# The attention branch's gate projection, moved from behind the heads to units of 128 columns between them

**Profile.** How to read it: one execution, slowest core, us unless ns; L and a number is a source line. 1 busy time by engine, 2 the same in 40 slices (tenths; PEclk the granted TensorE clock), 3 DMA queues, 4 the chain that set the end, 5 groups by cost and what they waited for, 6 DMA issues and landing times.

```text
span 2366.5 us, 34090 instructions
## 1 busy us (share of the span) xinstructions
PE 2244.9 (95%) x13330; PEld 1975.0 (83%) x13330; DVE 1516.0 (64%) x2798; ACT 974.0 (41%) x1611; POOL 34.2 (1%) x37
## 2 busy tenths in 40 slices
PE   7899999999999999999988999999989999889997
PEld 6689988789997999978866888888878989769997
DVE  6879887779888466653444533653565765556665
ACT  5554445565445444432224321222235444244342
POOL 0000000000000000000000000000000000000000
PEclk9999999999999999999979999999999999899999
DMA  5347765437774311122210333333213225305553
GB/s 184 98 140 246 242 220 175 130 116 240 235 237 150 112 54 37 45 73 77 85 44 10 97 96 94 97 98 98 90 55 89 63 64 155 104 27 176 173 179 106
DMA packets 177239, 284.62 MB, mean 120 GB/s; under 512 B 9460, under 2 KB 66932, under 8 KB 176824
## 3 DMA queue, kind: packets, MB, share of 16 engines
q1 hardware_dynamic: 174976, 276.60, 37.9%
q10 hardware_dynamic: 2104, 5.85, 0.7%
HBM read 281.37 MB, written 1.05 MB: 119 GB/s over the span
## 4 chain that ended last, share of the span: by engine, by line
PE 78%; DVE 11%; ACT 4%; DVEq 3%; issue 3%; DMA 1%; ACTq 0%; SPq 0%
PE bank L1918 22%; PE bank L1920 21%; PE bank L1919 21%; DVE WLO L933 3%; PE bank L2561 1%; PE bank L2368 1%; PE bank L2584 1%; ACT WHI L465 1%; PE bank L2307 1%; DMA RAW<-in_e_w_in 1%; PE bank L2308 1%; PE bank L2403 1%; PE bank L2390 1%; PE bank L2156 1%; ACT ARENA L858 1%
## 5 line engine op out<-in xcount | busy, mean ns | idle before, releaser
L933 DVE TENSOR_TENSOR WLO<-RAW,WHI 128x1024 fp32r<-128x1024 f32 (+2 forms) x500 | 582.1, 1171 | 516.1 <-ACT WHI L465 505.3
L465 ACT ACTIVATE WHI<-RAW 128x1024 fp32r<-128x1024 f32 (+2 forms) x500 | 506.4, 1016 | 904.3 <-PE bank L1920 870.8
L1918 PE MATMUL bank<-ATH,WHI 128*128 128x256 f32 (+1 forms) x2032 | 661.1, 325 | 10.4 <-DVE ARENA L1488 2.1
L1919 PE MATMUL bank<-ATL,WHI 128*128 128x256 f32 (+1 forms) x2032 | 653.1, 321 | 0.0
L1920 PE MATMUL bank<-ATH,WLO 128*128 128x256 f32 (+1 forms) x2032 | 652.8, 321 | 0.0
L1918 PEld LDWEIGHTS bank<-ATH,WHI 128*128 128x128 f32 x2032 | 388.3, 191 | 45.2 <-DVE WLO L933 3.4
L1919 PEld LDWEIGHTS bank<-ATL,WHI 128*128 128x128 f32 x2032 | 388.4, 191 | 28.4 <-issue 0.5
L1920 PEld LDWEIGHTS bank<-ATH,WLO 128*128 128x128 f32 x2032 | 388.1, 191 | 28.5
L1918 PE MATMUL bank<-WHI,ATH 128*128 128x512 f32 (+2 forms) x996 | 359.7, 361 | 12.2 <-DVE WLO L933 9.2
L1919 PE MATMUL bank<-WLO,ATH 128*128 128x512 f32 (+2 forms) x996 | 355.5, 357 | 0.0
L1920 PE MATMUL bank<-WHI,ATL 128*128 128x512 f32 (+2 forms) x996 | 355.3, 357 | 0.0
(11 more groups left out here) (290 smaller groups left out, 2444.1 us busy)
## 6 DMA issues: line engine op xcount, KB each, us to landing
RAW<-in_w_in SPq DMA_DIRECT2D x192, 512.0 KB, 3.7
RAW<-in_w_ff SPq DMA_DIRECT2D x128, 512.0 KB, 4.7
ARENA<-in_w_ada SPq DMA_DIRECT2D x64, 384.0 KB, 4.7
RAW<-in_o_w_in SPq DMA_DIRECT2D x24, 512.0 KB, 3.8
RAW<-in_e_w_in SPq DMA_DIRECT2D x16, 512.0 KB, 4.8
RAW<-in_w_ple_gate SPq DMA_DIRECT2D x16, 512.0 KB, 4.1
RAW<-in_w_br_gla SPq DMA_DIRECT2D x16, 512.0 KB, 3.5
RAW<-in_w_br_attn SPq DMA_DIRECT2D x16, 512.0 KB, 3.5
```

Source lines behind the costliest of these rows:

```text
L465: nc.scalar.activation(WHI[:, slot, 0:n], RAW[:, slot, 0:n], ACT.Copy).then_inc(hi_split, 1)
L933: V.tensor_tensor(WLO[:, slot, 0:n], RAW[:, slot, 0:n], WHI[:, slot, 0:n], ALU.subtract).then_inc(lo_split, 1)
L1918: mm(o, ah, bh, start=start, stop=False, skip_group_check=free)
L1919: mm(o, ah, bl, start=False, stop=False, skip_group_check=free)
```

**Timings so far.**

| what | value |
| --- | --- |
| median time | 2367.33 us (2366.81 to 2369.46) |
| the profiled execution | 2368.3 us, its span 2366.5 us, mean granted TensorE clock 0.977 |
| busy over the span | PE 95%, PEld 83%, DVE 64%, ACT 41% |
| layer 0, 1205 to 1215 us | PE 4.82 of 10 us, DVE 6.40, ACT 2.34, granted clock 0.77 |
| layer 0, 1215 to 1225 us | PE 7.22, DVE 5.44, ACT 2.72, granted clock 0.72 |
| layer 0, 1245 to 1255 us (heads) | PE 8.69, DVE 6.92, ACT 5.73, clock 1.00, DMA share 0.01 |
| layer 0, 1295 to 1305 us (za) | PE 10.00 (46 matmuls, one each 0.227 us), clock 1.00 |
| layer 1, 2060 to 2070 us | PE 6.91, DVE 6.21, ACT 1.63, granted clock 0.52 |
| layer 1, 2090 to 2100 us (heads) | PE 8.62, DVE 7.09, ACT 4.57, clock 1.00 |
| one head on the chain, layer 0 | 8.46 us (values of consecutive heads start at 1253.17 and 1261.63) |
| one head on the chain, layer 1 | 5.83 us (2073.14 and 2078.97) |
| one low part of a weight slot (DVE) | 1171 ns; one high part (ACT) 1016 ns |

**Computes.**

```python
def second_block(x, c, ctx, ...):
    for l in range(DEPTH):                      # DEPTH = 2
        ...
        pl = _split_proj(h_l @ w_in[l])         # latent, 256 x 1024 @ 1024 x 12832
        pc = _split_proj(h_c @ w_in[l])         # context
        q_l, k_l, v_l = _attn_heads(pl[4], pl[5], pl[6], q_norm_g[l], k_norm_g[l], rope)
        ...
        att_l = _sdpa_blocks(q_l, keys, vals)   # 8 heads of 128, 2 key/value heads, 512 keys
        ...
        if not last:
            att_c = _sdpa_blocks(q_c, k_c, v_c)

def _mixer_output(parts, att_o, gla_o, ...):
    z_attn, z_gla, mg = parts[7], parts[13], parts[14]
    ...
    br_b = (att_o * jax.nn.silu(z_attn)) @ w_br_attn_l      # z_attn: the gate projection that is moved
    g_a, g_b, g_c = jnp.split(jax.nn.sigmoid(mg + b_gate_l), N_BRANCH, axis=-1)
    return (g_a * br_a + g_b * br_b + g_c * br_c) @ w_out_l
```

**Modification.** The gate projection's weights are loaded as eight units of 128 columns by all 1024 rows, each filling one slot. One unit is 24 matmuls into bank 7. Unit 0 comes right behind the value product, the others between the steps of the heads by the table GATE_HALVES, unit 7 behind the last head. ScalarE copies each unit out of bank 7 (z_out) and makes the high part of the weight that follows in its slot; VectorE makes the low parts at six of its ten steps and two behind them. The sigmoids and the multiplication with the heads' output move into the stretch of the mixing gate's projection. The rotations use bank 6, which the values also use, and the first one is issued inside the value product. VectorE's order in a head changes: the store first, the division last. Rooms in SBUF move, so the mask and the decay weights are loaded again for layer 1.

```diff
...
+GATE_HALVES = {0: [(1, 0), (1, 1)], 1: [(2, 1)], 2: [(3, 0)], 3: [(3, 1)], 4: [(4, 0)], 5: [(4, 1)], 6: [(5, 0)], 7: [(5, 1)], 8: [(6, 0), (6, 1)]}
+GATE_DONE = {0: [1], 1: [2], 2: [], 3: [3], 4: [], 5: [4], 6: [], 7: [5], 8: [6, 7]}
+
 TRI_TILE, TRI_LEVEL, TRI_LAST = 0, 4 * P, 4 * P + 2 * P * (len(LEVELS) - 1)
...
             (f"k{n}", 1, [std(w, C_K, width=AKV * AD)]), (f"q{n}", 1, [std(w, C_Q + half * BLK) for half in range(2)]),
-            (f"v{n}", 1, [std(w, C_V, width=AKV * AD)]), (f"za{n}", 2, [std(w, C_ZA, BLK)]),
+            (f"v{n}", 1, [std(w, C_V, width=AKV * AD)]), (f"za{n}", 1, [[tall(w, C_ZA + (4 * q + u) * P) for u in range(SLOTS)] for q in range(2)]),
             gated("mgb", 1, io["w_br_attn_2"][layer]),
...
         ROTW = SPARE[:, :].rearrange("p (r n) -> p r n", r=2)
-        SIGA = at(15360, KC * TOK)
+        ZA = [at(a, TOK) for a in [6144 + u * TOK for u in range(4)] + [10240 + (AH + u) * TOK for u in range(2)] + [16384, 16384 + TOK]]
+        SIGA = [at(a, 4 * TOK, "p (c n) -> p c n", c=4) for a in (17408, 4096)]
+        GA = [at(a, 4 * TOK, "p (c n) -> p c n", c=4) for a in (10240, 12288)]
...
                 T.next(gemm_step, (GH + 1) * SLOTS)
-                if layer == 0:
-                    load_decay(1)
                 act.wait_ge(g_turned, (layer + 1) * GH * 2)
...
                             act.wait_ge(bt_ready, layer * 10 + 2)
+                        if j < 2 and b == 1:
+                            act.wait_ge(bt_ready, layer * 10 + 3 + j)
+                        if j == 0 and b == 1 and layer == 0:
+                            act.wait_ge(inputs_ready, 2)
+                            load_decay(1)
+                            act.dma_start(MASK, io["mask"]).then_inc(mask_in, 16)
                         if j < 2:
...
+                pieces_a = [n for n, _ in quads].index(f"za{layer}")
+                steps1 = T.now(gemm_step)
+
+                def gate_taken(u):
+
+                    act.wait_ge(gemm_step, steps1 + u + 1)
+                    nc.scalar.activation(ZA[u][:, 0:tq], bank[7][:, 0:tq], ACT.Copy).then_inc(z_out, 1)
+                    hi_unit(u % SLOTS, *order[pieces_a + u // SLOTS + 1][u % SLOTS])
+
+                gate_taken(0)
                 for n in range(AH + 1):
...
                         exps_of(n % 2)
-                segment(f"za{layer}", [4], sigmoid_z(SIGA))
-                segment(f"mgb{layer}", [4] * 4, sigmoid_g(1))
+                    for u in GATE_DONE[n]:
+                        gate_taken(u)
+                T.next(gemm_step, 2 * SLOTS)
+                act.drain()
+                for u in range(KC):
+                    nc.scalar.activation(SIGA[u // 4][:, u % 4, 0:tq], ZA[u][:, 0:tq], ACT.Sigmoid).then_inc(sig_done, 1)
+                segment(f"mgb{layer}", [4] * 4, sigmoid_g(1, GA))
...
-                def gate_blocks(room, times):
-                    for i in range(2):
-                        gate_block(i, room, lambda w: times(i, w))
-
-
-                dve.wait_ge(mask_in, 16)
+                dve.wait_ge(mask_in, 16 * (layer + 1))
                 drain()
...
-                def gated(first, then=lambda n: None):
+                def gate_a(i):
+                    w = SIGA[i][:, :, 0:tq]
+                    for c in range(4):
+                        dve.wait_ge(sig_done, T.next(sig_done))
+                        V.tensor_tensor(w[:, c, :], w[:, c, :], ZA[4 * i + c][:, 0:tq], ALU.mult)
+                        if c % 2:
+                            lo(1)
+                    drain()
+                    V.tensor_tensor(w, w, QG[:, i * 4 * TOK:(i + 1) * 4 * TOK].rearrange("p (c n) -> p c n", c=4)[:, :, 0:tq], ALU.mult)
+                    lo(1)
+                    split((BTH[:, 4 * i:4 * i + 4, 0:tq], BTL[:, 4 * i:4 * i + 4, 0:tq]), w, bt_ready)
+                    if layer == 0 and i == 0:
+                        V.memset(WD, 0.0).then_inc(inputs_ready, 1)
+                    lo(1)
+                    drain()
+
+                def gated(first, then=lambda n: None, rooms=G, gate=None):
                     def branch(n, c):
                         dve.wait_ge(bank_free[c], T.now(bank_free[c]) + 1)
-                        y, o, g = Y[:, n * 4 + c, 0:tq], bank[c][:, 0:tq], (GC if first else G)[n][:, c, 0:tq]
+                        y, o, g = Y[:, n * 4 + c, 0:tq], bank[c][:, 0:tq], rooms[n][:, c, 0:tq]
                         if first:
...
                         T.next(gemm_step, 4 * SLOTS)
-                        if first:
-                            gate_z(n)
+                        if gate:
+                            gate(n)
                         else:
...
-                gated(True)
+                gated(True, rooms=GC, gate=gate_z)
...
                     dve.wait_ge(a_rot, T.next(a_rot))
-                    V.tensor_tensor(ROTW[:, r, :], cst("sin"), bank[7][:, 0:S], ALU.mult)
+                    V.tensor_tensor(ROTW[:, r, :], cst("sin"), bank[6][:, 0:S], ALU.mult)
                     V.tensor_tensor(QS[:, r, 0:S], QS[:, r, 0:S], cst("cos"), ALU.mult)
...
                 for n in range(AH + 2):
-                    if n + 1 < AH:
-                        gain(n + 1)
-                    if 1 <= n <= AH:
-                        divide((n - 1) % 2)
-                    if n < AH:
-                        maxima(n)
                     if n >= 2:
...
                     if n + 1 < AH:
+                        gain(n + 1)
+                    if n < AH:
+                        maxima(n)
+                    if n + 1 < AH:
                         rotate((n + 1) % 2)
-                drain()
-                gate_blocks(SIGA, lambda i, w: V.tensor_tensor(
-                    w, w, QG[:, bass.ds(i * 4 * TOK, 4 * TOK)].rearrange("p (c n) -> p c n", c=4)[:, :, 0:tq], ALU.mult))
-                gated(False)
+                    if n in (0, 1, 2, 4, 6, 8):
+                        lo(1)
+                    if n < AH:
+                        divide(n % 2)
+                lo(2)
+                T.next(gemm_step, 2 * SLOTS)
+                drain()
+                gated(False, rooms=GA, gate=gate_a)
...
-            def rows_product(width, ready=None):
+            def rows_product(width, ready=None, after={}):
...
                         last.then_inc(gemm_step, 1)
+                    if slot in after:
+                        after[slot]()
...
                 query_sums()
-                rows_product(AKV * AD)
-                rotated(bank[7][:, 0:S], QS[:, 0, 0:S])
+                rows_product(AKV * AD, after={1: lambda: rotated(bank[6][:, 0:S], QS[:, 0, 0:S])})
+
+                def gate_unit(u, half):
+
+                    slot = u % SLOTS
+                    if half == 0:
+                        unit(slot)
+                        if layer or u:
+                            pe.wait_ge(z_out, layer * KC + u)
+                    for c in range(4 * half, 4 * half + 4):
+                        w = slice(c * P, (c + 1) * P)
+                        last = product(bank[7][:, 0:tq], WHI[:, slot, w], WLO[:, slot, w], ATH[:, c, 0:tq], ATL[:, c, 0:tq], c == 0, c == KC - 1)
+                    if half:
+                        last.then_inc(gemm_step, 1)
+
+                gate_unit(0, 0)
+                gate_unit(0, 1)
                 for b in bank_free[0:TT]:
...
                     pe.wait_ge(a_pt, T.next(a_pt))
-                    if hd:
-                        pe.wait_ge(a_stored, T.next(a_stored))
+                    pe.wait_ge(a_q, layer * AH + min(hd + 3, AH))
+                    if hd >= AH - 2:
+                        pe.wait_ge(a_stored, layer * AH + hd)
                     for s in range(TT):
...
                         scores(n % 2, n * AKV // AH)
+                    if n == 1:
+                        gate_unit(2, 0)
                     if n:
...
                     if n + 1 < AH:
-                        rotated(bank[7][:, 0:S], QS[:, (n + 1) % 2, 0:S])
+                        if n >= 2:
+                            pe.wait_ge(a_stored, layer * AH + n - 1)
+                        rotated(bank[6][:, 0:S], QS[:, (n + 1) % 2, 0:S])
+                    for u, half in GATE_HALVES[n]:
+                        gate_unit(u, half)
                     if n:
                         values(n - 1, (n - 1) * AKV // AH)
-                pe.wait_ge(a_stored, T.next(a_stored))
-                loop_blocks(2, lambda: cols_product(4, AT, tq))
+                gate_unit(7, 0)
+                gate_unit(7, 1)
                 gated(branch_ready())
```

More of the change, by code:

```diff
@@ L379, in mixer_kernel @@
         g_keys, g_kturned, g_kready, g_pair, g_level = (sem(n) for n in ("g_keys", "g_kturned", "g_kready", "g_pair", "g_level"))
-        g_min, g_abs, g_normed, piece_out = sem("g_min"), sem("g_abs"), sem("g_normed"), sem("piece_out")
+        g_min, g_abs, g_normed, piece_out, z_out = (sem(n) for n in ("g_min", "g_abs", "g_normed", "piece_out", "z_out"))
```

**After the run.** Faster: a run takes 1.2% less time than it did.

The changed kernel took 2342.3 us (median of 4 runs, 2334.53 to 2343.81) against 2367.07 us of the kernel before beside it (4 runs, 2366.31 to 2369.46): ratio 0.988, 95% interval 0.9864 to 0.9896. That is 25 us, or 1.0%, faster. Timed again beside the last experiments it gave 2341.96 against 2371.52 us, ratio 0.9874 (0.9851 to 0.9897).

The account below looks back on a forecast made before the run. Heads were taken as bound by a ring of four engines, TensorE its largest part. Of 52 us of holes some 8 remain and 3 us are lost: 2367 - 41 = 2326 us, range 2316 to 2343.

Parts of the forecast that it names:

- The holes of 52 us, of which some 8 would remain: Second block's heads: TensorE holes or low clock, 29 us in layer 0 and 22 us in layer 1, mostly filled by gate matmuls.
- The first hole and the low clock behind it: Layer 0, before the first scores: 5 us hole, then four score matmuls in 3.75 us, 1.72 at full clock; unit 0 covers it.
- Half a unit of gate work between the steps of a head: In the heads: 2.7 us (layer 0) or 1.4 us (layer 1) of gate matmuls covers the wait for ScalarE's copies.
- The rotation is done before the values want bank 6: In the heads of both layers: sharing bank 6 makes the values wait for nothing; no size given.
- 3 us lost where sigmoids and gating now stand beside the mixing gate in layer 1: Behind layer 1's heads: the moved sigmoids and gating cost 3 us in the mixing gate's stretch.
- The way to the other side: In the heads: added splits and copies lengthen the ring, nothing is hidden, about 2380 us; chance of slower 0.03.

Follow-up runs that it names:

- the last experiments: Unit 0 alone ahead, rotations in bank 7 (2349.66 us); changed kernel unedited (2341.96 us); all low parts behind split, layer 1's rotations in bank 5 (2326.62 us).

**Why the prediction was right or wrong.**

The main cause of the gain: work of TensorE that had nothing to do with the heads was put where TensorE stood still. The 384 matmuls of the gate projection (44 us in layer 0, 23 us in layer 1) had stood behind the heads; in front of them and between them lay holes and low clock of about 50 us. From the end of the value product to the first matmul of the mixing gate, layer 0 went from 127.2 to 100.0 us and layer 1 from 83.5 to 64.3 us, together 46.5 us less. With seven of the eight units of a layer (one unit is 128 columns, 24 matmuls) put back behind the heads and the rotations in a bank of their own, the two layers took 27.3 us more than with all units in place (the low parts of the gating stood behind its split in both).

The main cause of the shortfall: right behind the attention, in the stretch of the mixing gate, 16.4 us were lost again, because VectorE had weight preparation ahead of work that TensorE was about to wait for. With that order changed and nothing else, the 16.4 us were gone. Another 4.9 us were lost elsewhere: 46.5 less 16.4 less 4.9 is the 25.2 us between the two profiled executions.

Point by point:

- The prediction was a time of 2326 us, in a range of 2316 to 2343 us. The measured 2342.3 us is inside by less than 1 us, and 25 us of gain is well under the 41 us forecast. That the range held, with one term of the sum five times too small, is luck.
- The holes of 52 us, of which some 8 would remain: right. 46.5 us were taken out. TensorE's idle time in the two attentions fell from 37.5 to 3.1 us; the rest was low clock, and a few of the 52 us were no holes at all, as the wait for ScalarE's copies, counted whole as idle, held the next rotation (0.43 us of TensorE work a head).
- The first hole and the low clock behind it, which unit 0 should fill: right. In the kernel before, four score matmuls took 3.75 us after 5 us without work (3.77 us in layer 1), where 1.72 us is what they take in the heads, at a granted clock of 0.54 and in layer 1 of 0.53, close to the lower of the two levels (1.2 of 2.4 GHz); in the changed kernel the clock stays at 1.00. With unit 0 alone ahead of the heads and the rotations in a bank of their own, the two layers took 19.5 us less than before. The Trainium skill, "TensorE: Matmul & The Clock Gate", section "What's actually happening", says that the gate lets through half or all of the pulses and that activity releases the throttle; the trace agrees, with score matmuls at twice the time behind the hole (3.75 against 1.72 us).
- Half a unit of gate work between the steps of a head hides ScalarE's copies of the turned probabilities, and the high and low parts of weights added to the heads fit: right. In layer 0 a head became 9.66 us, all TensorE, against 8.46 us plus 2.7 us if nothing were hidden.
- "The rotation is done before the values want bank 6", the bank that both now use: right in layer 0, wrong in layer 1, where half a unit is only 1.4 us long. There a head took 6.63 us, on a chain of values, scores, maxima and rotation; with the rotation in another bank it took 6.17 us. That is about 3 us over seven heads, and without it the attention of layer 1 would have gained as much more; its stretch was 2.6 us shorter with the other bank. The Trainium skill, "PSUM — Partial Sum Buffer", section "PSUM bank collisions raise a hardware error", says that two engines must not access one bank in the same partition at the same time; no run here shows that. The sharers need the wait in any case, since the values overwrite what VectorE's rotation reads, and the runs show its price.
- "3 us lost where sigmoids and gating now stand beside the mixing gate in layer 1": this step failed. The term measured 16.4 us, 8.0 in layer 0 and 8.4 in layer 1. VectorE's gating had the low parts of three weight slots (what is left of a weight after its rounded high part) ahead of its split. The third of them can't be made before TensorE has used three of the four slots of the running product, and in layer 1's first hole already the first came late, because ScalarE made its high part only behind its eight sigmoids. ScalarE's sigmoids of the mixing gate wait for that split, since they write over the heads' output, and TensorE's next product waits for the sigmoids. TensorE stood still for 5.8 us in layer 0 and 5.2 us in layer 1, and the other 5.4 us are low clock: behind the hole at 1330 us one matmul took 0.43 us instead of 0.23. With all low parts moved behind the split, and nothing else changed, the kernel took 2322.1 us on a chip where the kernel before took 2372.8 (ratio 0.9778 against 0.988 and 0.9874), and the mixing gate's stretches (from its first matmul to the convolution's copies) were as long as in the kernel before, 105.8 and 108.2 us instead of 113.8 and 116.6, with VectorE's work in them the changed kernel's to within 0.5 us. I had counted how much work of VectorE and ScalarE would fit, and not looked at what stood ahead of what.
- Not foreseen at all: 4.9 us outside these stretches. 1.4 us of it was there before the change acts (a second trace of the changed kernel was 0.7 us shorter there than the kernel before, so this is from run to run), 0.3 us behind it, and 3.2 us between the convolution of layer 0 and the attention of layer 1, where the order is the same in both kernels. There TensorE was idle for 23.4 us before and 21.6 us after, but its mean granted clock was 0.99 before and 0.98 after. A second trace of the changed kernel had the same 602.3 us and 0.98, and the kernel with unit 0 alone ahead of the heads and the rotations in their own bank had 599.4 us and 0.99, against 599.1 us before. So the 3.2 us go with the clock and not with holes or order; why the clock differs is open. The last section shows one such place, where 1.7 us were lost.
- The way to the other side, nothing hidden and each head longer by the half unit and a split (about 2380 us), did not come about.

**What to carry to other kernels.**

Filler work for a waiting TensorE pays twice where the wait also costs the clock (here 5 us without work, then matmuls at twice their time), and it should be cut to the length of the holes; then follow the work that moved with it. Each engine runs in its own order, so an instruction that waits for the engine you want to keep busy (here the low part of a weight slot) must not stand ahead of one that this engine will soon wait for. And where a bank is shared to make room, write out the ring with the narrowest operand too: what a filler covers at 512 columns it may not cover at 256.

**What the runs showed of the hardware that was not expected.**

The same hole can be followed by full or by low clock. In the output branch of layer 1's linear attention both kernels have the same wait, of the same length. The kernel before, busy us and clock as above:

```profile
1970.00:1976.00 6.00, 3.78 (x32) 3.61 (x31) 4.41 (x7) 2.32 (x5) 0.00 (x0) 1.00 0.52 175
1976.00:1982.00 6.00, 6.00 (x52) 6.00 (x51) 2.45 (x2) 2.93 (x4) 0.00 (x0) 1.00 0.29 93
```

and the kernel after, the same work:

```profile
1954.00:1960.00 6.00, 3.78 (x30) 3.61 (x29) 4.26 (x7) 2.46 (x5) 0.00 (x0) 0.95 0.51 175
1960.00:1966.00 6.00, 6.00 (x42) 6.00 (x41) 2.28 (x2) 2.17 (x3) 0.00 (x0) 0.77 0.28 90
```

TensorE was busy for 3.78 of 6 us in both. Afterwards it made 52 matmuls in 6 us in one and 42 in the other. The Trainium skill, "TensorE: Matmul & The Clock Gate", section "What's actually happening", says that the number of slow matmuls at a kernel's start varies from run to run for one kernel; no run here counts them there. The whole time does go with the clock from run to run: the changed kernel's fastest run, 2334.53 us, had the highest mean granted clock, 0.978, and the other three, 2341.51 to 2343.81 us, had 0.974 or 0.975; timed again, its four runs lay between 2338.18 us at 0.978 and 2346.11 us at 0.972.
